# Five of sixteen feature tiles of some RMSNorms go from VectorE to GpSimd

**Profile.** One profiled execution on the slowest core, in us unless ns is written; L12 is line 12 of the kernel. 1 busy time (PEld: TensorE's weight loads), 2 busy tenths in 40 slices (PEclk: granted clock), 3 DMA queues, 4 the chain that ended last, 5 costly groups with the idle time before them and its releaser, 6 DMA issues.

```text
span 3387.1 us, 51302 instructions; the slowest of 8 cores (3246.3 to 3387.1 us)
## 1 busy us (share of the span) xinstructions
PE 3293.3 (97%) x19909; PEld 1768.5 (52%) x19909; DVE 1086.6 (32%) x1946; ACT 562.3 (17%) x1034; POOL 273.7 (8%) x521
## 2 busy tenths in 40 slices
PE   5999999999999999999999999999999999999996
PEld 1444444444456444444444446777765666666653
DVE  5312121212266303020302173555545122122175
ACT  3000000000123000000000033555531000000132
POOL 0000000000000000000000000000001011000110
PEclk9999999999999999999999999999999999999998
DMA  6544444444357445454444435444448566556674
GB/s 159 100 75 75 78 72 81 77 79 75 63 130 183 75 78 79 76 80 75 75 75 76 79 61 97 77 81 83 80 82 162 99 100 106 100 102 104 99 134 124
DMA packets 111619, 313.66 MB, mean 93 GB/s; under 512 B 18256, under 2 KB 33552, under 8 KB 111376
## 3 DMA queue, kind: packets, MB, share of 16 engines
q0 software_dynamic: 74560, 270.70, 47.7%
q1 hardware_dynamic: 36816, 39.60, 3.8%
HBM read 569.36 MB, written 11.57 MB: 172 GB/s over the span
## 4 chain that ended last, share of the span: by engine, by line
PE 94%; DVE 3%; DMA 1%; issue 1%; ACT 1%; SPq 0%; POOL 0%; DVEq 0%; ACTq 0%; POOLq 0%
PE bank L434 49%; PE bank L457 23%; PE bank L549 6%; PE bank L541 4%; PE bank L664 2%; PE bank L689 2%; PE bank L497 2%; PE bank L487 2%; PE bank L590 2%; PE bank L566 1%; DVE t1acc_l L932 1%; DMA W_l<-wg 1%; DVE X_l L944 1%; DVE H_l L990 1%; PE bank L410 0%
## 5 line engine op out<-in xcount | busy, mean ns | idle before, releaser
L457 PE MATMUL bank<-A_l,W_l 128*128 128x512 bf16 (+1 forms) x4224 | 844.1, 361 | 6.7 <-DVE H_l L990 6.2
L457 PEld LDWEIGHTS bank<-A_l,W_l 128*128 128x128 bf16 x4224 | 411.3, 98 | 437.1 <-issue 19.7
L434 PE MATMUL bank<-X_l,W_l 128*128 128x512 bf16 x2816 | 617.9, 382 | 3.7 <-DVE X_l L944 2.5
L434 PE MATMUL bank<-SX_l,W_l 128*128 128x512 bf16 x2816 | 608.8, 379 | 0.0
L990 DVE SCALAR_TENSOR_TENSOR H_l<-bank,H_l 128x512 f32<-128x512 f32 (+1 forms) x576 | 371.8, 646 | 408.3 <-PE bank L457 405.5
L970 DVE TENSOR_TENSOR A_l<-bank,t1silu_l 128x512 bf16<-128x512 f32 x176 | 121.6, 691 | 1070.9 <-PE bank L434 1068.9
L434 PE MATMUL bank<-Y_l,W_l 128*128 128x384 bf16 x2816 | 459.3, 326 | 0.4 <-DVE Y_l L944 0.4
L434 PEld LDWEIGHTS bank<-X_l,W_l 128*128 128x128 bf16 x2816 | 276.5, 98 | 346.2 <-issue 18.0
L434 PEld LDWEIGHTS bank<-SX_l,W_l 128*128 128x128 bf16 x2816 | 275.5, 98 | 332.0
L434 PEld LDWEIGHTS bank<-Y_l,W_l 128*128 128x128 bf16 x2816 | 275.4, 98 | 183.4 <-issue 1.8
L767 ACT ACTIVATE t1silu_l<-bank 128x512 f32<-128x512 f32 x176 | 105.1, 597 | 1580.7 <-PE bank L434 1580.6
(11 more groups left out here) (104 smaller groups left out, 1595.4 us busy)
## 6 DMA issues: line engine op xcount, KB each, us to landing
W_l<-gu POOLq DMA_DIRECT2D x264, 512.0 KB, 5.4
W_l<-dn POOLq DMA_DIRECT2D x132, 512.0 KB, 5.6
W_l<-wi POOLq DMA_DIRECT2D x62, 512.0 KB, 5.8
H_l<-xT SPq DMA_DIRECT2D x16, 1024.0 KB, 14.0
W_l<-wg POOLq DMA_DIRECT2D x26, 576.0 KB, 6.5
W_l<-wo POOLq DMA_DIRECT2D x26, 512.0 KB, 7.3
out<-H_l SPq DMA_DIRECT2D x8, 768.0 KB, 3.7
B_l<-s_fr SPq DMA_DIRECT2D x8, 384.0 KB, 9.1
```

What stands on the lines that cost most here:

```text
L434: ins = nc.tensor.matmul(bank[b0 + half][:, 0:w], lhsT=wt[:, c * 128:(c + 1) * 128], rhs=XN[ph][:, c, a:a + w], start=c == 0, stop=c == 15)
L457: ins = nc.tensor.matmul(bk[:, 0:w], lhsT=wt[:, col:col + 128], rhs=f["a"][:, jl, a:a + w], start=jl == 0, stop=jl == nj - 1)
```

**Starting point.**

- median of 3 runs: 3385.76 us (3380.81 to 3660.12)
- profiled execution: 3388.16 us, span of its slowest core 3387.1 us
- spans of the cores: even 3246.3 to 3250.8 us, odd 3375.0 to 3387.1 us
- busy, slowest core (odd): PE 97%, VectorE 32%, ScalarE 17%, GpSimd 8%
- granted TensorE clock: 0.992 to 0.994 on all cores

**Computes.**

```python
def reference(x, p, ...):
    h = x                                            # (4, 2048, 2048) f32
    h = h + 0.5 * swiglu(rms_norm(h, g_ffn1), w_ffn1_gu, w_ffn1_down)
    z = rms_norm(h, g_mix) @ w_in                    # q, k, v of 16 heads, forget logits
    o_a = chunked_relpos_attention(...)              # 8 heads, 576-key band
    o_b = forgetting_attention(...)                  # 8 heads, causal, decay by cumsum of log-sigmoid
    h = h + concat(o_a, o_b) @ w_out
    h = h + 0.5 * swiglu(rms_norm(h, g_ffn2), w_ffn2_gu, w_ffn2_down)
    gate = sigmoid(rms_norm(h, g_ple) @ w_ple_gate)
    h = h + gate * (p @ w_ple_proj)
    return rms_norm(h, g_final)

def rms_norm(x, g):
    return x * rsqrt(mean(x * x, axis=-1) + EPS) * g
```

**Change tried.** GpSimd normalises the tiles d = 2, 5, 8, 11 and 14 of these passes: on odd cores both groups of `mixa` and of `mix` and group 0 of `gate`; on all cores the last group of `out`. It has no instruction that is used here with two tensor operands and a scalar, so a tile is two instructions: H x gain into a scratch tile (the `silu` buffers, in turns), then scratch x rstd. They stand among the weight loads in GpSimd's stream: one tile of group 0 behind each of five loads, the five tiles of group 1 behind a later load. Every reader of normalised tiles waits for both engines' semaphores. On the odd cores the wait of GpSimd for the last tile of `mix`, with the memset behind it, stands behind the loads of the third head instead of the second.

```diff
+    def on_pool(nph, g, d):
+        if nph == "out":
+            return g == len(G2) - 1 and d % 3 == 2
+        return not early and (nph in ("mixa", "mix") or (nph, g) == ("gate", 0)) and d % 3 == 2
+
+    def xn_done(engine, nph, g, d):
+        engine.wait_ge("xn", at("xn", (nph, g, d - 1 if on_pool(nph, g, d) else d)))
+        theirs = [e for e in range(d + 1) if on_pool(nph, g, e)]
+        if theirs:
+            engine.wait_ge("xnp", at("xnp", (nph, g, theirs[-1])))
+
+    def norm_places(nph, g, d):
+        a, b = hcols(nph, g)
+        x0, x1 = xcols(nph, g)
+        gi = GAIN[nph] * 16 + d
+        return H[:, d, a:b] if nph == "out" else XN[nph][:, d, x0:x1], H[:, d, a:b], gains[:, gi:gi + 1], TEMP[nph]["rstd"][g % 2][:, 0:b - a]
+
+    beside = {}
+    if not early:
+        for ph in ("f1", "f1b", "f2"):
+            n0 = index[(ph, "down", LAST, 7)] + 1
+            for i in range(5):
+                beside[order[n0 + 3 + i]] = [(FFN[ph]["nx"], 0, 3 * i + 2)]
+            if ph != "f2":
+                beside[order[n0 + 8]] = [(FFN[ph]["nx"], 1, 3 * i + 2) for i in range(5)]
...
-                                PE.wait_ge("xn", at("xn", (ph, g, c)))
+                                xn_done(PE, ph, g, c)
...
         def normalise(nph, g, d):                      # VectorE
+            if on_pool(nph, g, d):
+                return
...
             nc.gpsimd.dma_start(out=W[s][:, 0:src.shape[-1]], in_=src).then_inc(S[f"d_w{s}"], tick(f"d_w{s}", key, 16))
+            for nph, g, d in beside.get(key, ()):
+                normalise(nph, g, d)
+
+        def normalise(nph, g, d):                      # GpSimd
+            dst, src, gain, r = norm_places(nph, g, d)
+            n = len(mine)
+            t = TEMP[nph]["silu"][n % 2][:, 0:src.shape[-1]]
+            POOL.wait_ge("rstd", at("rstd", (nph, g)))
+            if n >= 2:
+                POOL.wait_ge("xnp", at("xnp", mine[n - 2]))
+            nc.gpsimd.tensor_scalar(out=t, in0=src, scalar1=gain, scalar2=None, op0=ALU.mult).then_inc(S["xg"], tick("xg", (nph, g, d)))
+            POOL.wait_ge("xg", at("xg", (nph, g, d)))
+            nc.gpsimd.tensor_tensor(out=dst, in0=t, in1=r, op=ALU.mult).then_inc(S["xnp"], tick("xnp", (nph, g, d)))
+            mine.append((nph, g, d))
...
-            if h == 1:
+            if h == (1 if early else HEADS[2]):
...
         passes("gate", dram["wg"], True)
+        for d in range(2, 16, 3):
+            normalise("out", len(G2) - 1, d)
```

More of the change, by code:

```diff
@@ L66 @@
         + [f"d_{n}{i}" for n in ("kl", "vl", "bt") for i in range(2)] + [f"d_{n}{i}" for n in ("ks", "vs") for i in range(4)]
-        + ["d_g", "d_c", "d_cb", "d_fr", "d_xa", "d_xl", "d_out", "const",
+        + ["d_g", "d_c", "d_cb", "d_fr", "d_xa", "d_xl", "d_out", "const", "xg", "xnp",
            "gate", "up", "silu", "act", "down", "res", "sq", "add", "stat", "rstd", "xn",
@@ L485, in kv @@
                         for c in range(16):
-                            PE.wait_ge("xn", at("xn", ("mixa", pi, c)))
+                            xn_done(PE, "mixa", pi, c)
                             ins = nc.tensor.matmul(bk[:, 0:512], lhsT=wt[:, c * 128:(c + 1) * 128],
@@ L493, in kv @@
                         blocks = va_blocks(h)[pi]
-                        PE.wait_ge("xn", at("xn", ("mixa", 1 if blocks[-1] >= 4 else 0, 15)))
+                        xn_done(PE, "mixa", 1 if blocks[-1] >= 4 else 0, 15)
                         for m, blk in enumerate(blocks):
@@ L538, in proj_step @@
                     if h == 0:
-                        PE.wait_ge("xn", at("xn", ("mix", g, c)))
+                        xn_done(PE, "mix", g, c)
                     lhs = X1[:, c, a:b]
@@ L547, in proj_step @@
                 elif h == 0:
-                    PE.wait_ge("xn", at("xn", ("mix", p["g"], s)))
+                    xn_done(PE, "mix", p["g"], s)
                 ins = nc.tensor.matmul(bk[:, 0:p["n"]], lhsT=wt[:, s * 128:(s + 1) * 128], rhs=p["x"][:, s, p["c0"]:p["c0"] + p["n"]],
@@ L687, in gate @@
                         if i == 0:
-                            PE.wait_ge("xn", at("xn", ("gate", g, c)))
+                            xn_done(PE, "gate", g, c)
                         ins = nc.tensor.matmul(bank[b0][:, 0:w], lhsT=wt[:, c * 128:(c + 1) * 128], rhs=Y[:, c, a:a + w],
@@ L935, in normalise @@
         def normalise(nph, g, d):
-            a, b = hcols(nph, g)
+            if on_pool(nph, g, d):
+                return
             DVE.wait_ge("rstd", at("rstd", (nph, g)))
[L938 to L945, removed]
+            dst, src, gain, r = norm_places(nph, g, d)
+            nc.vector.scalar_tensor_tensor(out=dst, in0=src, scalar=gain, in1=r, op0=ALU.mult,
                                            op1=ALU.mult).then_inc(S["xn"], tick("xn", (nph, g, d)))
@@ L1226, in load @@
             nc.gpsimd.dma_start(out=W[s][:, 0:src.shape[-1]], in_=src).then_inc(S[f"d_w{s}"], tick(f"d_w{s}", key, 16))
+            for nph, g, d in beside.get(key, ()):
+                normalise(nph, g, d)
+        def normalise(nph, g, d):
+            dst, src, gain, r = norm_places(nph, g, d)
+            n = len(mine)
[7 more added lines that the diff above has]
+            mine.append((nph, g, d))
+        mine = []
         def ffn(ph, gu, dn):
@@ L1279, in pool @@
                 else:
-                    POOL.wait_ge("xn", at("xn", ("mix", len(G1) - 1, 15)))
+                    xn_done(POOL, "mix", len(G1) - 1, 15)
                     POOL.wait_ge("proj", at("proj", 0))
@@ L1312, in kv @@
         def kv():
-            SP.wait_ge("xn", at("xn", ("mixa", 0, 15)))
+            xn_done(SP, "mixa", 0, 15)
             load_x("f1b", 0, 1024)
-            SP.wait_ge("xn", at("xn", ("mixa", 1, 15)))
+            xn_done(SP, "mixa", 1, 15)
             nc.sync.dma_start(out=dram["s_xa"], in_=X1[:, :, 768:1024]).then_inc(S["d_xa"], tick("d_xa", 0, 16))
@@ L1338, in attention @@
                 SP.wait_ge("d_xa", at("d_xa", 0))
-                SP.wait_ge("xn", at("xn", ("mix", 0, 7)))
+                xn_done(SP, "mix", 0, 7)
                 nc.sync.dma_start(out=XA[:, 0:8, 0:256], in_=dram["s_xa"][:, 0:8]).then_inc(S["d_xl"], tick("d_xl", 1, 16))
-                SP.wait_ge("xn", at("xn", ("mix", 0, 15)))
+                xn_done(SP, "mix", 0, 15)
                 nc.sync.dma_start(out=XA[:, 8:16, 0:256], in_=dram["s_xa"][:, 8:16]).then_inc(S["d_xl"], tick("d_xl", 0, 16))
@@ L1372, in results @@
                 for q in range(4):
-                    SP.wait_ge("xn", at("xn", ("out", g, 4 * q + 3)))
+                    xn_done(SP, "out", g, 4 * q + 3)
                     nc.sync.dma_start(out=dram["out"][4 * q:4 * q + 4, :, a:a + w].rearrange("d p n -> p d n"),
```

**Estimate beforehand.** TensorE, busy 97% of the slowest (odd) core's span, was taken as the bound. Gains of 2.5 us before keys and values, 2.5 at head 0, 0.5 at the gate, 0.5 at the end, less 1, took 5 off 3385.8: 3381 us, range 3371 to 3391.

**Effect.** The kernel now needs 0.58% more time.

The changed kernel took 3404.3 us (median of 9 runs) against 3385.76 us before: 1.0058 of before, 95% interval 1.0045 to 1.0071, or some 19 us slower. The forecast was 3381 us.

What follows compares the result with a forecast made beforehand.

Steps and rivals of the forecast that it cites:

- That TensorE waits for VectorE at these places: TensorE waits for VectorE 4.6 us before keys and values, 5.6 at head 0, 2.2 at the last gate; final burst 8.56.
- About 3.3 us of work off VectorE in each pass: In each 512-wide pass of 16 tiles, five fewer normalise instructions take about 3.3 us of work off VectorE.
- less 1: Term of the sum for the whole kernel: 1 us lost by VectorE being slowed by GpSimd on the same memory.
- 1.6 to 2.0 us: Estimated time of one GpSimd tile, two instructions each somewhat over VectorE's 0.742 us, so the bursts give little.
- the break-even stated: In the bursts, GpSimd's five tiles break even at 2.1 us per tile, and at 1.7 us at the end.
- The way to the other side that was named: GpSimd at 3 us a tile or more: head 0 burst 4.6 us later, final 6.4, mixed passes give nothing; 3397 us.

**Why the prediction was wrong.**

The change made the kernel 19 us slower (1.0058, interval 1.0045 to 1.0071) where 5 us less were forecast. The main cause: each tile handed to GpSimd costs VectorE more than it spares. GpSimd's second instruction of a tile reads two tensors from SBUF, and while it runs, 1.3 us at 512 columns, a VectorE instruction with two SBUF tensors is as a rule held, for 0.5 to 1.1 us; its first instruction, which reads one tensor, makes one of VectorE's 0.3 to 0.6 us longer as well; what VectorE is spared is 0.67 us. With GpSimd doing nothing but five such multiplications per pass into scratch that nobody reads, and VectorE doing all 16 tiles, the three passes in which normalise instructions stand among residual additions and sums of squares (ahead of keys and values, ahead of head 0, at the gate) grew by 5.1, 5.1 and 4.6 us. With GpSimd's multiplications of one tensor in their place, they changed by 1.1, -1.0 and 0.6 us.

The second cause is GpSimd's rate, in the two bursts of normalise instructions (at head 0 and at the end of the kernel), where TensorE or the end waits for its tiles. An estimate of the shares, from GpSimd's instructions with VectorE idle beside them (3.0 us a tile at 512 columns, 2.4 at 384): by its rate alone five tiles would have made the bursts 14.8 and 11.9 us long instead of 10.7 and 8.56, so 4.1 and 3.3 us of their growth are rate. The rest of it, 3.4 us, and some 9 us in the other three passes are the two engines holding each other up: about 12 of 20 us.

Point by point:

- **That TensorE waits for VectorE at these places: right.** The prediction took a wait of 4.6 us before keys and values, 5.6 us at head 0, and an 8.56 us burst at the end. Those are the places where the time moved, only the other way. TensorE's long stretches between them, 999.2 and 666.1 us, did not change by 0.1 us.
- **"About 3.3 us of work off VectorE in each pass": the step that failed first.** The count was right, 11 instructions instead of 16. But in the pass ahead of keys and values the 14 additions of squares went from 0.679 to 0.981 us each (+4.2 us), and the 11 normalise instructions from 0.742 to 0.968 (+2.5 us): 6.7 us lost for 3.3 spared. Read one by one, the additions were lengthened beside GpSimd's two-tensor instructions and the normalise instructions beside its one-tensor ones. The first key product began 4.1 us later after its partition sum. The prediction had this as "less 1" us for the whole kernel, a size taken from no row, and it netted to a gain. With only the tiles of these three passes on GpSimd the kernel took 3391.0 and 3392.5 us, about 9 us over before, and the passes ahead of keys and values, ahead of head 0 and at the gate grew by 4.4, 2.3 and 2.2 us.
- **"1.6 to 2.0 us" for a GpSimd tile: wrong by its size.** It took 2.0 + 0.14 + 1.3 = 3.4 us at 512 columns and 2.7 at 384; the break-even stated was 2.1 and 1.7. With VectorE idle beside it, at the end of the burst, it still took 1.56 + 0.15 + 1.26 = 3.0 us, so even without any contention five tiles would have ended after VectorE's 16. The burst at head 0 went from 10.7 to 16.8 us and the final one from 8.56 to 13.2.
- **The way to the other side that was named (3 us a tile, 3397 us)** had the two bursts right only in their sum: 4.6 and 6.4 us against a measured 6.1 and 4.7, and errors of 1.5 and 1.7 us in opposite directions are luck. It fell short by what it said of the other three passes, that they would give nothing: they cost about 9 us.
- **The bursts are not a matter of the share alone.** With two tiles on GpSimd, which it finished 5 and 4 us before the end of the burst, VectorE took 12.25 us for 14 tiles and 9.65 us at the end, longer than for all 16 alone (10.69 and 8.56). At head 0 each of GpSimd's tiles made one normalise instruction 1.0 us longer by its two-tensor instruction and another 0.43 us longer by its one-tensor one: 1.4 us lost for 0.67 spared.

The Trainium skill, page GPSIMD Engine Reference, section Specifications, says that GpSimd's SBUF interfaces are shared with VectorE, with contention when a VectorE instruction has two SBUF inputs. The trace agrees, and shows the other side of it too: the residual additions, with one operand in PSUM and one in SBUF, kept their 0.68 us (512 columns) in every run.

The same page, section Elementwise — side-by-side cycle accounting, puts a two-tensor addition on GpSimd at some 2.6 cycles per element, and its Specifications put the clock at 1.2 GHz, by which 512 elements would be an estimated 1.1 us; the trace has 1.26 us for a two-tensor multiplication with VectorE idle and up to 1.50 beside it in the changed kernel. Its engine selection table calls one-input operations roughly line-rate; here the multiplication by a per-partition gain took 1.57 us alone for 512 elements, more than the two-tensor one, and the measurement decides.

A part of the difference was TensorE's clock. In the pass ahead of keys and values TensorE went through seven short waits for residual additions (6.1 us) instead of three (1.9 us), then a long one as before, and the first key product then ran at a mean granted clock of 0.54 (near the 1.2 GHz level) instead of 0.72. After, and then before; a line begins with its stretch, and the granted clock is the third number from its end:

```profile
976.60:982.60 6.00, 6.00 (x16) 2.20 (x17) 1.44 (x3) 0.36 (x1) 0.00 (x0) 0.54 0.75 225
```

```profile
973.00:977.50 4.50, 4.50 (x16) 1.81 (x16) 2.01 (x4) 0.27 (x1) 0.00 (x0) 0.72 0.37 109
```

The 16 matmuls took 6.3 us instead of 4.9, which is 1.4 of the 5.5 us by which that pass grew on this core. It went the other way at head 0, where the first value product ran at 1.00 (the 2.4 GHz level) instead of 0.63 (2012.7 to 2017.3 us before) and took 3.0 us instead of 4.6; without these 1.6 us that pass would have grown by 3.4 us and not by 1.8. It is a consequence that depends on where the waits fall, and not a cause of its own.

Open: which engine gives way when both want the memory. In the gate's pass an addition of VectorE that began together with GpSimd's two-tensor instruction kept its 0.54 us and GpSimd took 1.40 us instead of 0.99; in the pass ahead of keys and values it was mostly VectorE that waited. GpSimd's one-tensor instruction made one normalise instruction of VectorE 0.43 us longer in the burst at head 0 (1.17 instead of 0.74) whenever VectorE was still at work, also where GpSimd had not yet done any two-tensor work; as scratch work among the residual additions it left the normalise instructions at 0.741 us and gave way itself (1.88 us in the mean against 1.57). What decides was not tried. How the two engines would share with GpSimd's two-tensor instruction kept away from VectorE's was not tried either.

**What to carry to other kernels.**

A free GpSimd is no free help for VectorE: before moving work, look at how many SBUF tensors each side's instructions read. Where both read two, as here, each tile of 512 columns moved at head 0 cost VectorE 1.4 us of longer instructions for 0.67 us of work spared, however idle GpSimd was. What other kernels would lose depends on which instructions of VectorE run at the same time; a few dummy instructions into scratch measure it before anything is rebuilt.

**What the runs showed of the hardware that was not expected.**

- Where VectorE is the one held, a two-tensor GpSimd instruction keeps its time (1.27 us in the run with two-tensor scratch work, 1.26 with VectorE idle), and VectorE's additions grew from 0.68 to as much as 1.77 us. It is not always so: GpSimd's took 1.40 us instead of 0.99 four times in the gate's pass, and 1.77 instead of 1.27 once in the scratch run (512 columns), while the VectorE instruction that began with it or up to 0.1 us ahead kept its time.
- A one-tensor GpSimd instruction takes longer beside VectorE's (1.88 us in the mean as scratch work, 2.0 in the bursts, against 1.57 alone). As scratch work it left VectorE's normalise instructions at 0.741 us; in the burst at head 0 each made one of them take 1.17 us instead of 0.74.
- GpSimd's multiplication by a per-partition gain (1.57 us alone at 512 columns) is slower than its product of two tensors (1.26 us).
- Which instruction came first does not settle it. In the run with two-tensor scratch work a normalise instruction that began 0.15 us ahead of GpSimd's was held, 1.99 us instead of 0.74, and ended 0.56 us after it; another that began 0.10 us ahead took 0.75 us.
